# Starting the gate projections' line beside the merging of the first attention's groups

## The chip, the core and the metric

The kernel runs on one core of a Trainium2 chip: TensorE (PE, matmuls, with its weight loads PEld), VectorE (DVE), ScalarE (ACT), GpSimd (POOL) and SyncE (SP), whose queue issues nearly all DMAs. The engines run side by side, each in the order of its own program, and wait for each other by semaphores. The metric is the time of one execution on the device in microseconds.

## The reference

Two transformer blocks of width 1024 on 512 tokens. The change touches the first block alone. After a norm and a projection `z = h @ w_in`, split into parts, it computes

```
three groups of dilated window attention, each with its output, row maximum m_g and sum d_g
w_g = d_g * exp(m_g - max_g m_g);  o_a = sum(w_g * o_g) / sum(w_g)
y_a = (o_a * silu(g_a)) @ w_proj_a
o_b = rms_norm(scan forward + scan backward) * silu(g_b);  y_b = o_b @ w_proj_b
out = x + (sigmoid(zgate_a) * y_a + sigmoid(zgate_b) * y_b) @ w_out
```

The scans are gated linear recurrences over 16 chunks of 32 tokens, 8 heads. `g_a` has 512 columns and belongs to the merging. `g_b`, `zgate_b` and `zgate_a` have 1024 columns each; these three are the gate projections that the title speaks of. The second block's modulation (a product of two vectors with a 1024 x 6144 matrix for each of two layers) depends on nothing of the first block, and is computed inside it.

## The kernel before

All is float32. Each engine's order is the order in which the program text issues to it. A `Core` holds semaphores and PSUM banks; `settle` makes an engine wait for all that the core has issued so far, `step`, `landed` and `stored` count small steps, loads and stores. `products` issues for a list of products the weight loads (SP), the matmuls (PE) and the steps that empty the banks. `dense` is a projection on it: its weights come in chunks into a ring of two slots, and the first matmul of a chunk waits for the chunk. One matmul on float32 shows as two PE instructions in the trace.

`first_attention` projects and normalises q and k, runs `attention_heads`, and calls `merge_groups`. This brings the maxima and sums to rows of 8 partitions (L951), projects the attention's gate (`dense` with OFF_GA, Silu by ScalarE), runs a chain of small steps on VectorE (L967 to L983, one Exp by ScalarE), spreads the weights to 128 partitions by 12 matmuls (L987) that VectorE multiplies into the unnormalised outputs (L989), adds the groups and multiplies by the gate (L992 to L996), and projects with `w_proj_a`. `first_block` then stores the result (the spill, 2 MB), loads constants, and opens `beside(6)`: the first core keeps six banks, a second core gets two.

There `weave` asks three generators in turn for their next stage, until all are spent. `gated_recurrence` computes the lower bounds, qT and v before its first yield; then for each of two directions and two halves of the heads come a stage with the decays or transposes, two stages of products, and eight state rounds, each with two chunks (the matmuls of a state update at L1156, those of an output at L1180, the update by VectorE at L1171). `gate_products` computes 24 products of 128 columns, each in two halves of four matmuls (L1234). It has one weight buffer of 256 columns (two products, 1 MB) and one bank: the load of the next weights waits for the product before it, and each product waits for ScalarE's copy of the one before, which SP stores to DRAM (256 KB, L1242). `modulation` loads two vectors (the conditions), applies Silu, transposes, and then does 48 steps, each with a 1 MB load into its one slot (L1408) that waits for the step before (matmuls at L1426). Gate line and modulation take 49 calls of the weave each, the recurrence 46. All their loads and stores stand in SP's one queue in the order of the weave, and an SP instruction that waits holds back all behind it.

Of the kernel before, what the change touches and what calls it, by code (L numbers as in the profile page):

```python
# [449 lines left out]
            act.activation(out[:, t], x[:, t], ACT.Copy, scale=ss[:, t:t + 1]).then_inc(step.sem, step.one())  # L450


def rms_heads_by_stages(core, x, heads, n, gain, scale=1.0):


    dve, act = core.nc.vector, core.nc.scalar
    step, landed, stored = core.step, core.landed, core.stored
    with core.scope() as sb:
        sq = sb("squares", [P, heads, n])
        ss = sb("square_sums", [P, heads])  # L460
        core.settle(act)
        act.activation(sq[:, :, :], x, ACT.Square).then_inc(step.sem, step.one())
        yield True
        dve.wait_ge(step.sem, step.n)
        dve.tensor_reduce(ss[:, :], sq[:, :, :], AX.X, ALU.add).then_inc(step.sem, step.one())
        dve.wait_ge(step.sem, step.n)
        dve.tensor_scalar(ss[:, :], ss[:, :], 1.0 / n, EPS, ALU.mult, ALU.add).then_inc(step.sem, step.one())
        act.wait_ge(step.sem, step.n)
        act.activation(ss[:, :], ss[:, :], ACT.Sqrt).then_inc(step.sem, step.one())
        yield True  # L470
        dve.wait_ge(step.sem, step.n)
        dve.reciprocal(ss[:, :], ss[:, :]).then_inc(step.sem, step.one())
        if scale != 1.0:
            dve.wait_ge(step.sem, step.n)
            dve.tensor_scalar(ss[:, :], ss[:, :], scale, None, ALU.mult).then_inc(step.sem, step.one())
        dve.wait_ge(step.sem, step.n)
        if gain is not None:
            dve.wait_ge(core.landed.sem, core.landed.n)
        dve.tensor_tensor(x, x, bc(ss[:, :], n), ALU.mult).then_inc(step.sem, step.one())
        if gain is not None:  # L480
            dve.wait_ge(step.sem, step.n)
            dve.tensor_tensor(x, x, mid(gain, heads), ALU.mult).then_inc(step.sem, step.one())


def rms_heads(core, x, heads, n, gain, scale=1.0):

    for _ in rms_heads_by_stages(core, x, heads, n, gain, scale):
        pass


# [152 lines left out]
        products(core, 2 * NT, fill, take, turns, ready=True)  # L643


def first_attention(core, I, C, X, x_landed, hT, ya, scratch):

# [6 lines left out]
    with core.scope() as lasting:  # L656
# [4 lines left out]
        with core.scope() as sb:  # L661
# [47 lines left out]
            with core.weight_ring(512):  # L709
# [3 lines left out]
                with core.scope() as sb2:  # L713
                    x = [sb2("q_or_k", [P, NT, AW]) for _ in range(2)]
                    units = [(g, j) for g in range(NG) for j in range(2)]

                    def project(u):
                        g, j = units[u]
                        dense(core, hT, KT, SEQ, I["w_in"], (g * 3 + j) * AW, AW,
                              lambda e, tt, col, n, ps: copy(core, e, x[u % 2][:, tt, :], ps),  # L720
                              tiles=[(lambda k, tt=tt: own_tile(hT[:, k, :], g, tt)) for tt in range(NT)],
                              early=early if u == 0 else (), ready=u > 0)

                    def project_v(g):
                        if g:
                            tiles = [(lambda k, tt=tt: own_tile(hT[:, k, :], g, tt)) for tt in range(NT)]
                        else:
                            tiles = [(lambda k, a=a, b=b: hT[:, k, a:b]) for a, b in V0]
                        at = NG * NT + 1 - (NG - g) * NT if g else 0
                        dense(core, hT, KT, SEQ, I["w_in"], (g * 3 + 2) * AW, AW,  # L730
                              lambda e, tt, col, n, ps: copy(core, e, v[:ps.shape[0], at + tt, :], ps), tiles=tiles)

                    def norm(u):
                        g, j = units[u]
                        rms_heads(core, x[u % 2][:, :, :].rearrange("p t (h n) -> p (t h) n", n=HD), NQ, HD,
                                  gain[:, g, :] if j == 0 else None, HD ** -0.5 if j == 0 else 1.0)

                    def turn(u):
                        g, j = units[u]
                        if j:  # L740
                            transpose_tokens(core, x[u % 2], qkT[:, g, j], NT, C["ident"])
                            return

                        def fill(pe, i, bank):
                            for t in range(NT):
                                ins = pe.matmul(bank[:, t * P:t * P + P], x[u % 2][:, t, i * P:i * P + P],
                                                flip[:, :], start=True, stop=True)
                            return ins

                        products(core, PAIRS, fill, lambda e, i, bank: copy(core, e, qkT[:, g, j, i, :], bank[:, :]),  # L750
                                 turns)

                    project(0)
                    for u in range(len(units)):
                        norm(u)
                        if u + 1 < len(units):
                            project(u + 1)
                        else:
                            for g in range(NG):
                                project_v(g)  # L760
                        if u == 0:
                            bias_tiles()
                        turn(u)
            u = lasting("unnormalised", [P, PAIRS, NG, SEQ], side="right")
            with core.scope() as sb2:
                dve.wait_ge(bias_landed.sem, bias_landed.n)
                attention_heads(core, flip, sb2, qkT, v, bias, top, den, u)
        merge_groups(core, I, C, flip, lasting, hT, top, den, u,
                     ya[:, :, :].rearrange("p t (a n) -> p (t a) n", n=SEQ))

# [7 lines left out]
    return x.rearrange("p (t r) -> p r t", r=STRIDE)[:, tt, :]  # L780


def attention_heads(core, flip, sb, qkT, v, bias, top, den, u):


    nc = core.nc
# [3 lines left out]
            "scores_filled", "scores_taken", "max_ready", "exp_done", "transposed", "transposed_taken_v",  # L790
            "transposed_taken_s", "values_filled", "values_taken"))
    s = sb("scores", [P, 2, NT, SEQ])
    pT = sb("weightsT", [P, 2, NT, SEQ])
    low = sb("neg_max", [P, 2, NT, NG])
    s_bank, t_bank, o_bank = core.bank[0:3], core.bank[3:5], core.bank[5:8]

# [136 lines left out]

def merge_groups(core, I, C, flip, sb, hT, top, den, u, ya):

    nc = core.nc
    dve, act = nc.vector, nc.scalar
    step = core.step
    PAIRS = AH // 2
    oT = sb("attendedT", [P, PAIRS, SEQ])  # L940
# [18 lines left out]
                    bank[:AH, :].rearrange("p (r t) -> p r t", r=STRIDE))  # L959

    products(core, 2 * NG, fill, take, turns)
    with core.weight_ring(512):
        dense(core, hT, KT, SEQ, I["w_in"], OFF_GA, AW,
              lambda e, ct, t0, n, ps: e.activation(gate[:, ct, t0:t0 + n], ps, ACT.Silu),
              transposed=True, who=lambda i: "s")
        core.settle(dve)
        dve.tensor_tensor(best[:, :], m[:, 0], m[:, 1], ALU.max).then_inc(step.sem, step.one())  # L967
        dve.wait_ge(step.sem, step.n)
# [12 lines left out]
        dve.reciprocal(best[:, :], best[:, :]).then_inc(step.sem, step.one())  # L981
        dve.wait_ge(step.sem, step.n)
        dve.tensor_tensor(m[:, :, :], m[:, :, :], mid(best[:, :], NG), ALU.mult).then_inc(step.sem, step.one())  # L983

        def fill(pe, i, bank):
            c, g = i // NG, i % NG
            return pe.matmul(bank[:, :], pair[:, c, :], m[:, g, :], start=True, stop=True)  # L987

        products(core, PAIRS * NG, fill, lambda e, i, bank: e.tensor_tensor(  # L989
            u[:, i // NG, i % NG, :], u[:, i // NG, i % NG, :], bank[:, :], ALU.mult))  # L990
        core.settle(dve)
        dve.tensor_tensor(oT[:, :, :], u[:, :, 0, :], u[:, :, 1, :], ALU.add).then_inc(step.sem, step.one())  # L992
        dve.wait_ge(step.sem, step.n)
        dve.tensor_tensor(oT[:, :, :], oT[:, :, :], u[:, :, 2, :], ALU.add).then_inc(step.sem, step.one())
        dve.wait_ge(step.sem, step.n)
        dve.tensor_tensor(oT[:, :, :], oT[:, :, :], gate[:, :, :], ALU.mult).then_inc(step.sem, step.one())  # L996
        dense(core, oT, AW // P, SEQ, I["w_proj_a"], 0, D,
              lambda e, ct, t0, n, ps: copy(core, e, ya[:, ct, t0:t0 + n], ps), transposed=True, ready=False)


def log_decays(core, I, hT, bounds, z, k, d):
# [244 lines left out]
def first_block(core, I, C, X, x_landed, scratch, spill, gates, mod_dram):  # L1246
# [2 lines left out]
    step, landed, stored = core.step, core.landed, core.stored  # L1249
    with core.scope() as sb:  # L1250
        hT = sb("hT", [P, KT, SEQ])
        with core.scope() as sb2:
            ya = sb2("attention_out", [P, NT, D])
            first_attention(core, I, C, X, x_landed, hT, ya, scratch)
            core.store(spill, ya[:, :, :].rearrange("p t (a n) -> p (t a) n", n=SEQ))
        core.load(C["ones"][:, :, :], I["ones"].rearrange("d s t -> s d t"))
        with core.scope() as sb2:
            oT = sb2("recurrentT", [P, HH, SEQ])
            with core.beside(6) as other, other.scope() as beside:
                w, rows = beside("gate_weights", [P, KT, 2 * P]), beside("gate_rows", [P, SEQ])  # L1260
                weave(gated_recurrence(core, I, C, hT, oT, X[:, NT:NX, :].rearrange("p t (a b) -> p (t a) b", b=HB * P)),
                      gate_products(other, I, hT, w, rows, gates), modulation(other, I, C, mod_dram))

            branches_merged(core, I, C, X, oT, spill, gates)


def branches_merged(core, I, C, X, oT, spill, gates):
# [1954 lines left out]
```

## Time and profile before

| | us |
|---|---|
| median of three runs | 4846.86 |
| lowest, highest | 4832.71, 4848.53 |
| profiled execution | 4835.65 |
| its span | 4833.9 |
| TensorE busy | 3880.0 (80%) |
| VectorE busy | 1380.8 (29%) |
| ScalarE busy | 720.9 (15%) |
| mean granted TensorE clock | 0.882 |

The merging stands at 471 to 592 us of the span, the bounds, qT and v at 592 to 719, the woven rounds at 719 to 1381. A row of the timeline gives start, duration, engine, line, operation and tiles, and in brackets how long the engine had idled and who released it. A row that merges several instructions gives the first start and the time from there to the last end. The clock is a share of full speed: 1.00 is 2.4 GHz, 0.50 is 1.2 GHz.

### The profile page before, as it was taken

The page shows a single profiled execution, that of the slowest core. Times are in us where ns is not written, and L with a number is a line of the kernel's source. Part 1 is how long each engine was busy: PE and PEld are TensorE (multiplying, and loading weights), DVE is VectorE, ACT ScalarE, POOL GpSimd, SP SyncE. Part 2 cuts the span into 40 slices and gives each one's busy share as a digit, 9 for nine tenths or more (in the row PEclk, how much of TensorE's full clock was granted, in tenths as well). Part 3 has the DMA queues.
Part 4 walks back from the last instruction along what each step waited for, and adds up shares of the span by engine and source line. Part 5 has one row for each costly group of instructions (what it writes and reads, how often), then busy time and mean ns, then how long its engine had stood idle before and what let it go on. Part 6 is the DMA issues. An engine that isn't in the chain of part 4 may idle for free. (4 is left out here: it accounts for less than half of the span.)

```text
span 4833.9 us, 55527 instructions
## 1 busy us (share of the span) xinstructions
PE 3880.0 (80%) x23423; PEld 2353.0 (49%) x23423; DVE 1380.8 (29%) x2575; ACT 720.9 (15%) x1357; POOL 114.5 (2%) x88
## 2 busy tenths in 40 slices
PE   7997698989977875984799976887878678847776
PEld 4666266565533542853333324577777535522222
DVE  2313222213321077533100002245554324320000
ACT  1112001001011023311100001122222212110000
POOL 0000000000000000000111110000000000000000
PEclk9988799888889987996899998977888889969999
DMA  3100122332451100013799982000000100159999
GB/s 113 70 18 2 57 99 86 126 122 96 134 186 55 36 21 0 1 44 123 278 396 397 394 294 82 22 1 1 2 2 2 63 30 10 54 205 403 403 402 362
DMA packets 237723, 627.40 MB, mean 130 GB/s; under 512 B 39284, under 2 KB 87396, under 8 KB 230438
## 3 DMA queue, kind: packets, MB, share of 16 engines
q1 hardware_dynamic: 227430, 600.78, 33.2%
q0 software_dynamic: 10048, 23.07, 2.1%
q8 instruction: 188, 3.08, 0.3%
q14 instruction: 57, 0.47, 0.0%
HBM read 589.07 MB, written 34.75 MB: 129 GB/s over the span
## 5 line engine op out<-in xcount | busy, mean ns | idle before, releaser
L377 PE MATMUL bank<-weights_l,hT_l 128*128 128x512 f32 (+2 forms) x1824 | 607.9, 496 | 40.7 <-DMA weights_l<-in_w_in 20.5
L377 PEld LDWEIGHTS bank<-weights_l,hT_l 128*128 128x128 f32 x1824 | 388.1, 217 | 258.9 <-issue 176.7
L373 PE MATMUL bank<-hT_l,weights_l 128*128 128x512 f32 (+1 forms) x928 | 329.2, 518 | 39.2 <-DMA weights_l<-in_w_in 24.6
L1721 PE MATMUL bank<-expert_weights_l,expert_tokensT_l 128*32 128x512 f32 x3072 | 338.8, 597 | 11.0 <-DMA expert_weights_l<-in_moe_w 9.6
L1921 PE MATMUL bank<-expert_weights_l,expert_tokensT_l 128*64 128x512 f32 x1024 | 246.4, 629 | 86.2 <-DMA expert_weights_l<-in_moe_w 85.1
L373 PEld LDWEIGHTS bank<-hT_l,weights_l 128*128 128x128 f32 x928 | 179.0, 194 | 188.0 <-issue 164.5
L1234 PE MATMUL bank<-hT_l,gate_weights_r 128*128 128x512 f32 x384 | 223.3, 735 | 18.5 <-DMA gate_weights_r<-in_w_in 18.5
L1721 PEld LDWEIGHTS bank<-expert_weights_l,expert_tokensT_l 128*32 128x32 f32 x3072 | 107.4, 110 | 228.3 <-issue 221.8
L1921 PEld LDWEIGHTS bank<-expert_weights_l,expert_tokensT_l 128*64 128x64 f32 x1024 | 80.9, 143 | 241.4 <-issue 182.6
L1756 PE MATMUL bank<-expert_weights_l,rows 128*32 128x512 f32 x1536 | 167.9, 592 | 0.9 <-ACT rows L1796 0.9
L377 PE MATMUL bank<-weights_l,mixedT_l 128*128 128x512 f32 x320 | 142.0, 607 | 27.8 <-DMA weights_l<-in_ev_w_out 14.9
L1921 PE MATMUL bank<-expert_weights_l,hiddenT_l 128*64 128x512 f32 x512 | 116.9, 598 | 43.2 <-DMA expert_weights_l<-in_moe_w 43.2
L1234 PEld LDWEIGHTS bank<-hT_l,gate_weights_r 128*128 128x128 f32 x384 | 88.5, 242 | 122.5 <-issue 109.4
L1806 DVE TENSOR_TENSOR rows<-rows,bank 128x512 f32<-128x512 f32 x16 | 11.0, 688 | 368.5 <-ACT rows L1788 368.5
L1171 DVE SCALAR_TENSOR_TENSOR state_l<-state_l,exp_cumulative_l,bank 128x128 f32<-128x128 f32 x224 | 62.9, 343 | 186.1 <-PE bank L1180 185.3
L377 PEld LDWEIGHTS bank<-weights_l,mixedT_l 128*128 128x128 f32 x320 | 62.3, 195 | 106.3 <-issue 106.3
L2649 DVE TENSOR_TENSOR rows<-rows,bank 128x512 f32<-128x512 f32 x96 | 66.0, 688 | 146.6 <-PE bank L2640 141.6
L1756 PEld LDWEIGHTS bank<-expert_weights_l,rows 128*32 128x32 f32 x1536 | 53.1, 110 | 112.1 <-issue 111.0
L1984 DVE TENSOR_TENSOR hidden_l<-silu_l,bank 128x512 f32<-128x512 f32 x16 | 11.0, 688 | 329.3 <-PE bank L1921 329.3
L2300 PE MATMUL bank<-identity,scores_l 128*128 128x128 f32 (+1 forms) x704 | 98.9, 283 | 6.4 <-ACT scores_l L2286 6.4
L1604 POOL DMA_INDIRECT expert_rows_l<-normed_rows,row_numbers_l x16 | 15.3, 957 | 3721.3 <-DVE row_numbers_l L1600 3717.1
L2300 PEld LDWEIGHTS bank<-identity,scores_l 128*128 128x128 f32 (+1 forms) x704 | 91.6, 192 | 19.8 <-ACT scores_l L2286 10.4
(472 smaller groups left out, 5237.2 us busy)
## 6 DMA issues: line engine op xcount, KB each, us to landing
expert_weights_l<-in_moe_w SPq DMA_DIRECT2D x192, 2048.0 KB, 25.1
ada_weights_r<-in_ada_w SPq DMA_DIRECT2D x48, 1024.0 KB, 5.0
weights_l<-in_w_in SPq DMA_DIRECT2D x10, 2048.0 KB, 7.9
weights_l<-in_w_in SPq DMA_DIRECT2D x16, 1024.0 KB, 5.3
gate_weights_r<-in_w_in SPq DMA_DIRECT2D x12, 1024.0 KB, 6.3
weights_l<-in_od_w_in SPq DMA_DIRECT2D x7, 1024.0 KB, 5.4
gate<-gate_rows_r SPq DMA_DIRECT2D x24, 256.0 KB, 2.4
weights_l<-in_ev_w_in SPq DMA_DIRECT2D x3, 2048.0 KB, 10.8
```

The costliest lines, as they stand in the source:

```text
L373: ins = pe.matmul(bank[:n, :m], w_sb[:, k, s:s + n], xT[:, k, t:t + m], start=k == 0, stop=k == kt - 1)
L377: ins = pe.matmul(bank[:rows_of_tile(x), :n], x, w_sb[:, k, :n], start=k == 0, stop=k == kt - 1)
L1171: ins = dve.scalar_tensor_tensor(out=new[:, s], in0=old[:, s], scalar=cum[:, hh, c * CH + edge:c * CH + edge + 1], in1=kv_bank[i % 2][:, s ...
L1234: ins = pe.matmul(bank[:, :], w[:, k, s:s + P], hT[:, k, :], start=k == 0, stop=k == KT - 1)
L1604: pool.indirect_dma_start(out=rows[:, q, :], out_offset=None, in_=normed[w], in_offset=bass.IndirectOffsetOnAxis(ap=idx[:, q:q + 1], axis= ...
L1721: return pe.matmul(bank[q * STRIP:(q + 1) * STRIP, :], xs[:, k, e, g * STRIP:(g + 1) * STRIP], w[:, j, h * HALF:(h + 1) * HALF], start=k = ...
L1756: return pe.matmul(bank[q * STRIP:(q + 1) * STRIP, :], rows, w2[:, f % DEEP, m * HALF:(m + 1) * HALF], start=f == first, stop=f == last)
L1806: dve.tensor_tensor(hid, hid, w3_bank[:, :], ALU.mult)
L1921: ins = pe.matmul(bank[h * S:h * S + S, :], rows(k), ring[r][:, k % DEEP, h * HALF:(h + 1) * HALF], start=k == 0, stop=k == KT - 1)
L1984: dve.tensor_tensor(hid[:, e % 2, :], silu[:, e % 2, :], core.bank[2 + e % 2][:, :], ALU.mult) \
L2300: ins = pe.matmul(t_bank[m % 2][:b - a, i * P:i * P + P], s[:, n % R, a:b], core.ident[:, :], start=True, stop=True)
L2649: return e.tensor_tensor(dst[:, s, :], add[:, s, :], src, ALU.add)
```

## The change

`merge_groups` becomes a generator with six yields, and its chain is issued ahead of the attention gate's projection. `first_block` passes a function `merge` that opens `beside(6)`, begins `gate_products`, and asks it for two stages after each stage of the merging: twelve of its 49. The rest runs in the weave as before. The adds to attendedT are made per pair of heads inside the step that empties the bank. To make room, the squares of the q and k norms and the transposed attention weights lie in the memory of `attention_out`, and the gate's weight buffer is held from the block's start.

```diff
-    pT = sb("weightsT", [P, 2, NT, SEQ])
...
-        merge_groups(core, I, C, flip, lasting, hT, top, den, u,
-                     ya[:, :, :].rearrange("p t (a n) -> p (t a) n", n=SEQ))
+        merge(merge_groups(core, I, C, flip, lasting, hT, top, den, u,
+                           ya[:, :, :].rearrange("p t (a n) -> p (t a) n", n=SEQ)))
...
     products(core, 2 * NG, fill, take, turns)
+    yield True
     with core.weight_ring(512):
-        dense(core, hT, KT, SEQ, I["w_in"], OFF_GA, AW,
-              lambda e, ct, t0, n, ps: e.activation(gate[:, ct, t0:t0 + n], ps, ACT.Silu),
-              transposed=True, who=lambda i: "s")
         core.settle(dve)
...
         dve.tensor_tensor(m[:, :, :], m[:, :, :], mid(best[:, :], NG), ALU.mult).then_inc(step.sem, step.one())
-
+        yield True
+        dense(core, hT, KT, SEQ, I["w_in"], OFF_GA, AW,
+              lambda e, ct, t0, n, ps: e.activation(gate[:, ct, t0:t0 + n], ps, ACT.Silu),
+              transposed=True, who=lambda i: "s")
+        gated = core.emptied_s.n
+        yield True
+        yield True
...
-        products(core, PAIRS * NG, fill, lambda e, i, bank: e.tensor_tensor(
-            u[:, i // NG, i % NG, :], u[:, i // NG, i % NG, :], bank[:, :], ALU.mult))
-        core.settle(dve)
-        dve.tensor_tensor(oT[:, :, :], u[:, :, 0, :], u[:, :, 1, :], ALU.add).then_inc(step.sem, step.one())
...
+        def take(e, i, bank):
+            c, g = i // NG, i % NG
+            ins = e.tensor_tensor(u[:, c, g, :], u[:, c, g, :], bank[:, :], ALU.mult)
+            if g < NG - 1:
+                return ins
+            linked(e, core.link_v, ins)
+            linked(e, core.link_v, e.tensor_tensor(oT[:, c, :], u[:, c, 0, :], u[:, c, 1, :], ALU.add))
+            linked(e, core.link_v, e.tensor_tensor(oT[:, c, :], oT[:, c, :], u[:, c, 2, :], ALU.add))
+            return e.tensor_tensor(oT[:, c, :], oT[:, c, :], gate[:, c, :], ALU.mult)
+
+        pe.wait_ge(step.sem, step.n)
+        dve.wait_ge(core.emptied_s.sem, gated)
+        products(core, PAIRS * NG, fill, take, ready=True)
+        yield True
         dense(core, oT, AW // P, SEQ, I["w_proj_a"], 0, D,
               lambda e, ct, t0, n, ps: copy(core, e, ya[:, ct, t0:t0 + n], ps), transposed=True, ready=False)
+        yield True
...
+            def merge(stages):
+
+                other = both.enter_context(core.beside(6))
+                gate_line.append(gate_products(other, I, hT, w, rows, gates))
+                for _ in stages:
+                    for _ in range(2):
+                        next(gate_line[0], 0)
...
+            weave(gated_recurrence(core, I, C, hT, oT, X[:, NT:NX, :].rearrange("p t (a b) -> p (t a) b", b=HB * P)),
+                  gate_line[0], modulation(core.other, I, C, mod_dram))
```

TensorE from the transposes of the merging to the first weights of the recurrence, as it stands before. L951 are those transposes, L373 on `hT` is the attention gate's projection and later qT, L987 the spreading, L373 on `attendedT` the projection with w_proj_a.

```order
L951 MATMUL bank<-flip_l,den_l 8x128 x12
L373 MATMUL bank<-hT_l,weights_l 128x512 x32
L987 MATMUL bank<-max_rows_l,pair_rows_l 128x512 x12
L373 MATMUL bank<-attendedT_l,weights_l 128x512 x32
L373 MATMUL bank<-hT_l,weights_l 128x512 x64
```

The same place on TensorE in the changed kernel, where L1248 is the gate line (four to a half):

```order
L954 MATMUL bank<-flip_l,den_l 8x128 x12
L1248 MATMUL bank<-hT_l,gate_weights_r 128x512 x12
L373 MATMUL bank<-hT_l,weights_l 128x512 x32
L1248 MATMUL bank<-hT_l,gate_weights_r 128x512 x16
L994 MATMUL bank<-max_rows_l,pair_rows_l 128x512 x12
L1248 MATMUL bank<-hT_l,gate_weights_r 128x512 x8
L373 MATMUL bank<-attendedT_l,weights_l 128x512 x32
L1248 MATMUL bank<-hT_l,gate_weights_r 128x512 x8
L373 MATMUL bank<-hT_l,weights_l 128x512 x64
```

Eleven halves have moved ahead of qT; between the 16 in the third group lies the first change of gate weights, between the 8 behind the spreading the second.

SP's queue from the merging to the spill as it stands before, where the row with w_in is the attention gate's weights and the last row the spill:

```order
L140 DMA pair_rows_l<-in_pair_rows 8x512
L323 DMA weights_l<-in_w_in 128x8x512
L323 DMA weights_l<-in_w_proj_a 128x4x512 x2
L149 DMA attention_outT<-attention_out_l 128x4096
L140 DMA ones<-in_ones 128x2x128
```

The same place on SP in the changed kernel, where L1256 are the stores of the gate line's products:

```order
L140 DMA pair_rows_l<-in_pair_rows 8x512
L323 DMA gate_weights_r<-in_w_in 128x8x256
L1256 DMA gate<-gate_rows_r 128x512
L323 DMA weights_l<-in_w_in 128x8x512
L1256 DMA gate<-gate_rows_r 128x512
L323 DMA gate_weights_r<-in_w_in 128x8x256
L1256 DMA gate<-gate_rows_r 128x512 x2
L323 DMA gate_weights_r<-in_w_in 128x8x256
L323 DMA weights_l<-in_w_proj_a 128x4x512 x2
L1256 DMA gate<-gate_rows_r 128x512
L149 DMA attention_outT<-attention_out_l 128x4096
```

Each of the three weight loads of the merging, and the spill, now stands behind a store that waits for a product and its copy.

SP's queue behind the last weights of v in the changed kernel; before, the rows of the conditions stood behind one load of gate weights and no store:

```order
L1256 DMA gate<-gate_rows_r 128x512
L323 DMA gate_weights_r<-in_w_in 128x8x256
L140 DMA conditions_r<-in_c 8x128
L140 DMA conditions_r<-in_c_ctx 8x128
L1430 DMA ada_weights_r<-in_ada_w 128x2048
L1436 DMA bias_then_mod_r<-in_ada_b 2x512 x4
L323 DMA weights_l<-in_w_in 128x8x256 x4
```

The store of the sixth product has come ahead of the conditions, and with it its wait for the half that TensorE does behind v.

## Rows read from the trace of the kernel before

**Rows 1.** Timeline of PE, from the merging to the first decays.

```profile
477.53 2.78 PE L951 MATMUL bank<-flip_l,den_l 128*8 128x128 f32 x24
...
489.50 29.79 PE L373 MATMUL bank<-hT_l,weights_l 128*128 128x512 f32 x64 [9.19 <-DMA weights_l<-in_w_in]
...
533.17 20.84 PE L987 MATMUL bank<-max_rows_l,pair_rows_l 8*128 8x512 f32 x24 [13.87 <-DVE max_rows_l L983]
561.97 29.41 PE L373 MATMUL bank<-attendedT_l,weights_l 128*128 128x512 f32 x64 [7.96 <-DVE attendedT_l L996]
...
606.78 56.64 PE L373 MATMUL bank<-hT_l,weights_l 128*128 128x512 f32 x128 [15.40 <-DMA weights_l<-in_w_in]
...
689.80 28.87 PE L377 MATMUL bank<-weights_l,hT_l 128*128 128x256 f32 x133
...
731.91 28.38 PE L377 MATMUL bank<-weights_l,hT_l 128*128 128x256 f32 x121 [10.26 <-DMA weights_l<-in_w_in]
```

**Rows 2.** Timeline of SP's queue: start, and time to the last issue's end.

```profile
471.35 0.29 SPq L140 DMA_DIRECT2D pair_rows_l<-in_pair_rows  x1
...
481.56 0.37 SPq L323 DMA_DIRECT2D weights_l<-in_w_in  x1
...
592.09 0.34 SPq L149 DMA_DIRECT2D attention_outT<-attention_out_l  x1
...
692.24 1.02 SPq L140 DMA_DIRECT2D conditions_r<-in_c  x1
...
722.12 0.36 SPq L1408 DMA_DIRECT2D ada_weights_r<-in_ada_w  x1
...
723.73 38.47 SPq L323 DMA_DIRECT2D weights_l<-in_w_in  x4
```

**Rows 3.** Busy times and granted clock of two stretches of the merging.

```profile
core 0: us, PE busy (x) PEld busy (x) DVE busy (x) ACT busy (x) POOL busy (x), PEclk, DMA share, GB/s
...
479.00:480.50 1.50, 1.31 (x13) 0.89 (x10) 1.02 (x1) 0.34 (x2) 0.00 (x0) 1.00 0.00 0
...
533.00:555.00 22.00, 20.84 (x24) 7.80 (x24) 8.40 (x14) 0.00 (x0) 0.00 (x0) 0.50 0.00 0
```

**Rows 4.** DMA issues in the rounds: count, size, median us to landing.

```profile
ada_weights_r<-in_ada_w SPq DMA_DIRECT2D x48, 1024.0 KB, 5.0
gate_weights_r<-in_w_in SPq DMA_DIRECT2D x12, 1024.0 KB, 6.3
```

**Rows 5.** Timelines of DVE and ACT: one product of the spreading, one copy.

```profile
535.37 0.69 DVE L989 TENSOR_TENSOR unnormalised_l<-unnormalised_l,bank 128x512 f32<-128x512 f32 x1 [2.26 <-PE bank L987]
...
1345.76 0.59 ACT L1240 COPY gate_rows_r<-bank 128x512 f32<-128x512 f32 x1 [14.47 <-PE bank L1234]
```

**Rows 6.** Timeline of PE in the last head's state rounds and behind them.

```profile
1260.53 3.84 PE L1146 MATMUL bank<-keys_then_scoresT_l,values_l 128*128 128x128 f32 x32 [0.88 <-DVE rows L1138]
...
1268.33 5.38 PE L1234 MATMUL bank<-hT_l,gate_weights_r 128*128 128x512 f32 x8
...
1304.72 1.04 PE L1426 MATMUL bank<-ada_weights_r,conditionsT_r 128*2 128x512 f32 x8
...
1309.88 2.07 PE L1156 MATMUL bank<-values_l,rows 32*128 32x128 f32 x8 [2.03 <-DVE state_l L1171]
1311.88 1.92 PE L1180 MATMUL bank<-queries_scaled_l,state_l 128*128 128x32 f32 x8
...
1340.23 1.97 PE L1180 MATMUL bank<-queries_scaled_l,state_l 128*128 128x32 f32 x16
1342.04 3.68 PE L1234 MATMUL bank<-hT_l,gate_weights_r 128*128 128x512 f32 x8
...
1377.28 1.04 PE L1426 MATMUL bank<-ada_weights_r,conditionsT_r 128*2 128x512 f32 x8 [1.52 <-DMA ada_weights_r<-in_ada_w]
```

**Rows 7.** Busy times and granted clock of two stretches in those rounds.

```profile
1309.90:1313.60 3.70, 3.70 (x16) 3.48 (x17) 1.12 (x4) 0.00 (x0) 0.00 (x0) 0.50 0.94 312
...
1324.00:1326.60 2.60, 2.60 (x5) 1.21 (x5) 1.12 (x4) 0.00 (x0) 0.00 (x0) 0.50 0.01 3
```

More of the change, by code:

```diff
@@ L450, in rms_tokens, with rms_heads_by_stages @@
             act.activation(out[:, t], x[:, t], ACT.Copy, scale=ss[:, t:t + 1]).then_inc(step.sem, step.one())
-def rms_heads_by_stages(core, x, heads, n, gain, scale=1.0):
+def rms_heads_by_stages(core, x, heads, n, gain, scale=1.0, sq=None):
     dve, act = core.nc.vector, core.nc.scalar
@@ L458, in rms_heads_by_stages @@
     with core.scope() as sb:
-        sq = sb("squares", [P, heads, n])
+        if sq is None:
+            sq = sb("squares", [P, heads, n])[:, :, :]
         ss = sb("square_sums", [P, heads])
         core.settle(act)
-        act.activation(sq[:, :, :], x, ACT.Square).then_inc(step.sem, step.one())
+        act.activation(sq, x, ACT.Square).then_inc(step.sem, step.one())
         yield True
         dve.wait_ge(step.sem, step.n)
-        dve.tensor_reduce(ss[:, :], sq[:, :, :], AX.X, ALU.add).then_inc(step.sem, step.one())
+        dve.tensor_reduce(ss[:, :], sq, AX.X, ALU.add).then_inc(step.sem, step.one())
         dve.wait_ge(step.sem, step.n)
@@ L482, in rms_heads_by_stages, with rms_heads @@
             dve.tensor_tensor(x, x, mid(gain, heads), ALU.mult).then_inc(step.sem, step.one())
-def rms_heads(core, x, heads, n, gain, scale=1.0):
-    for _ in rms_heads_by_stages(core, x, heads, n, gain, scale):
+def rms_heads(core, x, heads, n, gain, scale=1.0, sq=None):
+    for _ in rms_heads_by_stages(core, x, heads, n, gain, scale, sq):
         pass
@@ L643, in first_norm, with first_attention @@
         products(core, 2 * NT, fill, take, turns, ready=True)
-def first_attention(core, I, C, X, x_landed, hT, ya, scratch):
+def first_attention(core, I, C, X, x_landed, hT, ya, scratch, merge):
     nc = core.nc
@@ L735, in norm @@
                         rms_heads(core, x[u % 2][:, :, :].rearrange("p t (h n) -> p (t h) n", n=HD), NQ, HD,
-                                  gain[:, g, :] if j == 0 else None, HD ** -0.5 if j == 0 else 1.0)
+                                  gain[:, g, :] if j == 0 else None, HD ** -0.5 if j == 0 else 1.0,
+                                  ya[:, 0:NT // 2, :].rearrange("p t (a n) -> p (t a) n", n=HD))
                     def turn(u):
@@ L766, in first_attention @@
                 dve.wait_ge(bias_landed.sem, bias_landed.n)
-                attention_heads(core, flip, sb2, qkT, v, bias, top, den, u)
-        merge_groups(core, I, C, flip, lasting, hT, top, den, u,
-                     ya[:, :, :].rearrange("p t (a n) -> p (t a) n", n=SEQ))
+                attention_heads(core, flip, sb2, qkT, v, bias, top, den, u,
+                                ya[:, :, :].rearrange("p (h t) (a n) -> p h (t a) n", h=2, n=SEQ))
+        merge(merge_groups(core, I, C, flip, lasting, hT, top, den, u,
+                           ya[:, :, :].rearrange("p t (a n) -> p (t a) n", n=SEQ)))
 V0 = ((0, 64), (64, 192), (192, 320), (320, 448), (448, 512))
@@ L780, in own_tile, with attention_heads @@
     return x.rearrange("p (t r) -> p r t", r=STRIDE)[:, tt, :]
-def attention_heads(core, flip, sb, qkT, v, bias, top, den, u):
+def attention_heads(core, flip, sb, qkT, v, bias, top, den, u, pT):
     nc = core.nc
@@ L936, in merge_groups @@
     nc = core.nc
-    dve, act = nc.vector, nc.scalar
+    pe, dve, act = nc.tensor, nc.vector, nc.scalar
     step = core.step
@@ L987, in fill @@
             return pe.matmul(bank[:, :], pair[:, c, :], m[:, g, :], start=True, stop=True)
-        products(core, PAIRS * NG, fill, lambda e, i, bank: e.tensor_tensor(
-            u[:, i // NG, i % NG, :], u[:, i // NG, i % NG, :], bank[:, :], ALU.mult))
-        core.settle(dve)
-        dve.tensor_tensor(oT[:, :, :], u[:, :, 0, :], u[:, :, 1, :], ALU.add).then_inc(step.sem, step.one())
[L993 to L996, printed above, removed]
+        def take(e, i, bank):
[11 more added lines that the diff above has]
+        yield True
         dense(core, oT, AW // P, SEQ, I["w_proj_a"], 0, D,
               lambda e, ct, t0, n, ps: copy(core, e, ya[:, ct, t0:t0 + n], ps), transposed=True, ready=False)
+        yield True
 def log_decays(core, I, hT, bounds, z, k, d):
@@ L1251, in first_block @@
         hT = sb("hT", [P, KT, SEQ])
[L1252 to L1264, printed above, removed]
+        with core.other.scope() as right, ExitStack() as both:
+            w, rows = right("gate_weights", [P, KT, 2 * P]), right("gate_rows", [P, SEQ])
+            gate_line = []
+            def merge(stages):
[4 more added lines that the diff above has]
+                        next(gate_line[0], 0)
+            with core.scope() as sb2:
+                ya = sb2("attention_out", [P, NT, D])
+                first_attention(core, I, C, X, x_landed, hT, ya, scratch, merge)
+                core.store(spill, ya[:, :, :].rearrange("p t (a n) -> p (t a) n", n=SEQ))
+            core.load(C["ones"][:, :, :], I["ones"].rearrange("d s t -> s d t"))
+            oT = sb("recurrentT", [P, HH, SEQ])
+            weave(gated_recurrence(core, I, C, hT, oT, X[:, NT:NX, :].rearrange("p t (a b) -> p (t a) b", b=HB * P)),
+                  gate_line[0], modulation(core.other, I, C, mod_dram))
+        branches_merged(core, I, C, X, oT, spill, gates)
 def branches_merged(core, I, C, X, oT, spill, gates):
```

## The prediction

> **What bounds the kernel now.** I read the page's engine table and slices first (TensorE busy 80% of 4833.9 us), then the timeline of each engine around the merging of the groups, then the granted clock stretch by stretch, then the rounds of the recurrence, since the gate's line ends there. The reader is to see two different things. From 471 to 607 us TensorE is the engine all wait for, and it has four holes: it waits 9.2 us for the 2 MB of the attention gate's weights, 13.9 us for VectorE's chain on 8 rows, 8.0 us for the three adds and products that make attendedT, and 15.4 us for the spill, the constants and the next weights [rows 1]. From 804 to 1378 us three lines take turns on TensorE in rounds: a step of the recurrence, half a gate product, a step of the modulation. There TensorE is nearly always busy, but its clock falls in the recurrence's small matmuls and rises again only inside a gate half [rows 6, 7].
>
> **What the change does to the order.** Twelve of the gate line's 49 stages are issued during the merging: five whole products p0 to p4 and the first half of p5. The second half of p5 stands in the first round, behind v. Each product is 16 instructions of 0.43 us, a half 3.4 us (3.68 with its tail [rows 6]). A restart after a hole costs about 2.1 more: the 64 instructions of each projection took 29.79 and 29.41, and 64 x 0.43 is 27.5 [rows 1]. The other edits (squares and transposed weights placed in attention_out's memory) add no instruction and I price them at nothing: the same settles stood there before.
>
> **Merging, step by step.** Times are on the clock of the profiled run.
> - p0 starts when the transposes end, 480.3 [rows 1]; its weights were issued behind the pair rows at about 471.9 and land 6.3 later [rows 4]. The clock was full at that moment [rows 3]: p0 ends 487.2. VectorE's chain, 13 us from about 481.5, runs beside it and is over at 494.6.
> - The gate's 2 MB load now stands in SP's queue behind p0's store, which waits for ScalarE's copy (0.59 and about 0.25 of signals [rows 5]). It is issued at 488.5 instead of 481.56 [rows 2]; it took 7.9 before, and 256 KB go ahead of it: 497.0. TensorE does p1's first half meanwhile (488.1 to 491.5) and then waits 5.5. The projection runs 497.0 to 526.8, 7.5 later than before.
> - p1's second half: 530.2. Only then can p2's weights be asked for, since the line has one weight buffer: copy, store, load at 531.4, landed 537.7. Nothing else is queued on TensorE before p2: a hole of 7.5. p2 with a cold start 9.0, its copy 0.85 (one bank), p3's first half 3.4: 551.0.
> - The 12 products that spread the weights: before, 20.84 us at a granted clock of 0.50 though TensorE was busy 95% [rows 1, 3]. Now they begin at full clock; I take the first four at 0.85 and eight at 1.7, 17.1 in all. Bounds: VectorE's 24 instructions of 0.69 [rows 5], 16.6 plus signals, with TensorE free after 10.3; and 20.8. End 568.1, VectorE's last product 3 later.
> - p3's second half (cold, 5.6), copy, store, p4's weights asked for at 574.9, landed 581.2; p4's first half 5.6: 586.8. The two loads of w_proj_a, which before landed long ahead, now follow p4's weights in the queue and land about then. The last projection starts 586.8 instead of 561.97 and takes 27.5: it ends 614.3 instead of 591.4. **+22.9**; with the spreading at VectorE's pace and no cold starts about +13, with it all at half clock +27.
>
> **After the merging.** p4's second half and p5's first fill the hole before the recurrence for nothing on TensorE. But the store of p4 stands before the spill in SP's queue and waits for 3.4 of matmuls and a copy. The spill was issued 0.7 after the projection [rows 1, 2] and now 4.7 after it, and the constants, the next weights and the first matmul hang on it: **+4.0** (bounds +3.5 and +5).
>
> **The first round.** v ended at 718.7. The conditions had been asked for at 692.24, so the ada load went out at 722.12, the decays' weights at 723.73, and TensorE resumed at 731.91 [rows 1, 2]. Now p5's store waits for p5's second half behind v (3.4 and a copy), the next gate weights go out 4.7 after v, and the conditions only after them. Lying behind that 1 MB they land about 11 after v; Silu, transposition and copy take at most the 3.4 that stood there before, I take 1.6. The ada load goes out 12.6 after v instead of 3.4: **+9.2**. If the 4 KB overtake the 1 MB they land 2 us after their issue (pair rows 471.35, matmuls 473.3): +6.5.
>
> **Rounds.** Rounds 2 to 37 keep a gate half each and its place against the loads: 0. From round 38 (the eight state rounds of the last head, then four of the modulation alone) there is none.
> - State rounds. Before, 1260.53 to 1342.04: 81.5 us. Without the dense half nothing raises the clock: at 0.50 the matmuls of one state update take 2.07 and those of one output 1.92, and from 1324.00 to 1326.60, with a gate half running, the clock still stood at 0.50 [rows 6, 7]. So 7.8 (the first, still at full clock, 1260.53 to 1268.33) + 6 x 2 x (2.07 + 1.92) + 3.8 (last) + 7 modulation steps + 2.0 (the wait for VectorE, which adds the modulation's bias, in the row of 1309.88). A modulation step took 1.04 at full clock and is not seen at half; bounds 1.04 and 2.1, I take 2.0, as all other forms double. 75.5: **-6.0** (bounds -13 and 0).
> - Tail. Before, 1342.04 to 1378.3. Now one step, then four of a load (5.0 [rows 4]) and 2.0: 30.2 instead of 36.3, **-6.1** (bounds -10.5 and -4).
>
> **Sum.** +22.9 + 4.0 + 9.2 - 6.0 - 6.1 = **+24.0**. The profiled execution took 4835.65, 1.75 of it around its span, so 4859.7 on its terms. It is 11 us faster than the median of the three runs (4832.7 to 4848.5); against that median, 4870.9, and I predict 4870. A difference under 0.3% (14.5 us) can't be told from none here.
>
> **A rule against one term.** The stretch 1309.90 to 1313.60 shows TensorE 100% busy at 0.50 [rows 7], and the spreading 95% busy at the same clock [rows 3]. The Trainium skill, "TensorE: Matmul & The Clock Gate", Part 1, says that "the default state is throttled, and activity releases the throttle". By busy time alone that would bring the gateless rounds back to full clock, which is the first rival; these two stretches speak against it, short as the first is.
>
> **Rivals.**
> - Warm rounds: the clock stays full in rounds 38 to 49. Then a round is bound by the ada load, 5.0 + 1.04 = 6.1: 7.8 + 1.0 + 7 x 6.1 = 51.5 for the state rounds (-30), 25.4 for the tail (-10.9). Sum -5: 4842, no change. For it: the gate half behind the last state round ran 3.68, at full clock [rows 6]. Against it: [rows 7]. Chance 0.12.
> - Cheap front: the spreading runs at VectorE's pace, no hole is long enough for a cold start, the conditions overtake: +13 + 4 + 6.5 - 12 = +11, 4858, no change that can be told. For it: the clock is full when p0 begins, and dense work now stands on both sides of most holes. Against: holes of 5.5, 7.5 and 6.3 remain, and the projection behind the hole of 9.2 paid a cold start [rows 1]. Chance 0.16.
> - Faster: both together, with the place in rounds 38 to 49. The moved halves really come off a line that TensorE bounds: +13 + 4 + 6.5 - 41 = -17, 4830. It decides if a gateless round takes under 7.5 us: eight rounds at 10.2 give back at least 21, the tail 9. Chance 0.07.
> - That VectorE's chain is not hidden after all would change nothing in the sum: it is over at 494.6, before the projection even has its weights.
> - Forecast as worked out, 0.65.
>
> **How the numbers follow.** Slower is the forecast's 0.65 and 0.03 of the cheap front (its part above +14.5): 0.68. No change is the rest of the cheap front, 0.13, and 0.11 of the warm rounds: 0.24. Faster is 0.07 and 0.01 of the warm rounds: 0.08. The forecast's own bounds, merging +13 to +27, then +13.2, rounds and tail -8 to -20, give +6 to +32: 4853 to 4879 from the median. The low end goes down to 4842, for the warm rounds and for runs as fast as the profiled one; the high end to 4885, for a spill and a first round that cost more than taken.
>
> **What would show it.** In the changed profile: VectorE's chain under p0 (about 481 to 495) right; idle before the attention gate's projection near 5 us, and TensorE waits on the gate's weights of 6 to 8 us before p2 and p4; w_proj_a's projection ending 13 to 27 later; the spill 4 to 5 after it instead of 0.7; the gap after v from 13 to about 22; granted clock near 0.5 and rounds of 9 to 10 us in the last eight state rounds. Wrong if those rounds take 6 to 7 us, or if the projection ends within 10 us of where it did.

## The result and the profile after

The changed kernel takes 4862.41 us (median of 16 runs, 4852.12 to 4872.87), the kernel before 4845.72 (median of 16). The ratio is 1.0038, 95% interval 1.0027 to 1.0048: by it 18 us slower, 13 to 23. The profiled spans are 4852.8 and 4833.9, 18.9 apart. Read off the two timelines of TensorE:

| mark | before | after | difference so far | this step |
|---|---|---|---|---|
| last transposes end | 480.31 | 478.62 | -1.7 | -1.7 |
| w_proj_a's projection ends | 591.38 | 612.63 | +21.3 | +22.9 |
| first matmul of qT | 606.78 | 631.40 | +24.6 | +3.4 |
| v ends | 718.67 | 743.71 | +25.0 | +0.4 |
| decays begin | 731.91 | 766.32 | +34.4 | +9.4 |
| last head's state rounds begin | 1260.53 | 1295.78 | +35.3 | +0.8 |
| last state round ends | 1342.20 | 1367.33 | +25.1 | -10.1 |
| last modulation step ends | 1378.32 | 1398.33 | +20.0 | -5.1 |
| span ends | 4833.9 | 4852.8 | +18.9 | -1.1 |

The timeline of TensorE after, against [rows 1]; L1248 is the gate line (8 instructions to a half), L994 the spreading:

```profile
475.84 2.78 PE L954 MATMUL bank<-flip_l,den_l 128*8 128x128 f32 x24
478.56 7.13 PE L1248 MATMUL bank<-hT_l,gate_weights_r 128*128 128x512 f32 x16
486.46 3.67 PE L1248 MATMUL bank<-hT_l,gate_weights_r 128*128 128x512 f32 x8 [0.77 <-ACT gate_rows_r L1254]
495.51 29.27 PE L373 MATMUL bank<-hT_l,weights_l 128*128 128x512 f32 x64 [5.38 <-DMA weights_l<-in_w_in]
...
535.00 9.40 PE L1248 MATMUL bank<-hT_l,gate_weights_r 128*128 128x512 f32 x16 [6.78 <-DMA gate_weights_r<-in_w_in]
...
548.77 16.45 PE L994 MATMUL bank<-max_rows_l,pair_rows_l 8*128 8x512 f32 x24
...
579.03 6.14 PE L1248 MATMUL bank<-hT_l,gate_weights_r 128*128 128x512 f32 x8 [7.62 <-DMA gate_weights_r<-in_w_in]
585.00 27.63 PE L373 MATMUL bank<-attendedT_l,weights_l 128*128 128x512 f32 x64
...
631.40 8.99 PE L373 MATMUL bank<-hT_l,weights_l 128*128 128x512 f32 x16 [10.89 <-DMA weights_l<-in_w_in]
...
755.71 0.29 PE L400 MATMUL bank<-identity,conditions_r 16*128 16x16 f32 x1 [8.57 <-ACT conditions_r L1414]
766.32 58.15 PE L377 MATMUL bank<-weights_l,hT_l 128*128 128x256 f32 x256 [10.32 <-DMA weights_l<-in_w_in]
```

The holes of 13.87 for VectorE and 7.96 for attendedT are gone. In their place stand three waits for weights, 5.38, 6.78 and 7.62, and nine halves of gate matmuls. SP's queue tells why, against [rows 2]; the second column is the time to the issue's end:

```profile
486.40 0.34 SPq L1256 DMA_DIRECT2D gate<-gate_rows_r  x1
486.80 0.43 SPq L323 DMA_DIRECT2D weights_l<-in_w_in  x1
...
616.72 0.34 SPq L1256 DMA_DIRECT2D gate<-gate_rows_r  x1
617.21 0.34 SPq L149 DMA_DIRECT2D attention_outT<-attention_out_l  x1
623.73 0.38 SPq L140 DMA_DIRECT2D ones<-in_ones  x1
626.03 1.01 SPq L323 DMA_DIRECT2D weights_l<-in_w_in  x2
...
747.79 0.34 SPq L1256 DMA_DIRECT2D gate<-gate_rows_r  x1
748.17 0.43 SPq L323 DMA_DIRECT2D gate_weights_r<-in_w_in  x1
748.78 0.48 SPq L140 DMA_DIRECT2D conditions_r<-in_c  x1
756.47 0.36 SPq L1430 DMA_DIRECT2D ada_weights_r<-in_ada_w  x1
```

The attention gate's weights and the spill go out right behind a gate product's store, which had to wait for that product; the conditions go out behind such a store and 1 MB of gate weights.

The state rounds of the last head after, against [rows 6], and the granted clock in them, against [rows 7] (columns of the second: window, its length, busy time and count of PE, PEld, DVE, ACT, POOL, then PEclk, DMA share, GB/s):

```profile
1295.78 3.84 PE L1160 MATMUL bank<-keys_then_scoresT_l,values_l 128*128 128x128 f32 x32 [0.87 <-DVE rows L1152]
...
1312.75 1.89 PE L1448 MATMUL bank<-ada_weights_r,conditionsT_r 128*2 128x512 f32 x8
1314.57 2.07 PE L1170 MATMUL bank<-values_l,rows 32*128 32x128 f32 x8
1316.57 1.92 PE L1194 MATMUL bank<-queries_scaled_l,state_l 128*128 128x32 f32 x8
1318.41 2.07 PE L1170 MATMUL bank<-values_l,rows 32*128 32x128 f32 x8
...
1363.71 3.62 PE L1194 MATMUL bank<-queries_scaled_l,state_l 128*128 128x32 f32 x16
...
1375.99 1.89 PE L1448 MATMUL bank<-ada_weights_r,conditionsT_r 128*2 128x512 f32 x8 [5.20 <-DMA ada_weights_r<-in_ada_w]
```

```profile
1305.00:1342.00 37.00, 36.43 (x156) 28.79 (x152) 10.78 (x34) 0.00 (x0) 0.00 (x0) 0.50 0.34 114
```

Without the dense half TensorE is still busy 98% of the time, at half clock.

### The profile page after: what moved, and what is told of

Read it like the earlier page. It is cut to its first block and busy times, and to the rows that moved or that the text cites. A ratio compares the mean times of both kernels' runs of the same rounds, so it can differ in the third digit from the quotient of the medians.

```text
span 4852.8 us, 55534 instructions
## 1 busy us (share of the span) xinstructions
PE 3882.2 (80%) x23423; PEld 2358.7 (49%) x23423; DVE 1380.6 (28%) x2584; ACT 720.9 (15%) x1357; POOL 114.7 (2%) x88
## 5 line engine op out<-in xcount | busy, mean ns | idle before, releaser
L373 PE MATMUL bank<-hT_l,weights_l 128*128 128x512 f32 (+1 forms) x928 | 327.5, 516 | 30.9 <-DMA weights_l<-in_w_in 16.3
L373 PEld LDWEIGHTS bank<-hT_l,weights_l 128*128 128x128 f32 x928 | 178.6, 193 | 179.1 <-issue 147.1
L1248 PE MATMUL bank<-hT_l,gate_weights_r 128*128 128x512 f32 x384 | 221.3, 731 | 29.6 <-DMA gate_weights_r<-in_w_in 27.3
L1248 PEld LDWEIGHTS bank<-hT_l,gate_weights_r 128*128 128x128 f32 x384 | 87.1, 237 | 137.7 <-issue 107.3
L2322 PEld LDWEIGHTS bank<-identity,scores_l 128*128 128x128 f32 (+1 forms) x704 | 91.1, 191 | 19.6 <-ACT scores_l L2308 10.4
## 6 DMA issues: line engine op xcount, KB each, us to landing
weights_l<-in_ev_w_in SPq DMA_DIRECT2D x3, 2048.0 KB, 10.4
```

The lines of the kernel that those rows point to most:

```text
L373: ins = pe.matmul(bank[:n, :m], w_sb[:, k, s:s + n], xT[:, k, t:t + m], start=k == 0, stop=k == kt - 1)
L1248: ins = pe.matmul(bank[:, :], w[:, k, s:s + P], hT[:, k, :], start=k == 0, stop=k == KT - 1)
L2322: ins = pe.matmul(t_bank[m % 2][:b - a, i * P:i * P + P], s[:, n % R, a:b], core.ident[:, :], start=True, stop=True)
```

## The experiments

Each ratio is against runs of the kernel before on the same chip. "Merging" is from the last transposes' end to the end of w_proj_a's projection (111.1 before, 134.0 after); "rounds" is from the first transposes of the keys to the last modulation step's end (581.5 before, 566.5 after).

**The chain alone moved.** The merging asks the gate line for no stage; all else is as changed.

```diff
                 for _ in stages:
-                    for _ in range(2):
-                        next(gate_line[0], 0)
+                    pass
```

> The changed kernel, but no stage of the gate line is asked for during the merging: the chain ahead of the attention gate's projection and the fused adds stay, the gate line begins in the first round as before. Theory (the loss comes from the loads, stores and matmuls of the gate line in the merging): the projection starts near 488 as before, the hole of 13.9 is gone, the spreading begins at full clock (16.5 instead of 20.8), the hole of 8.0 shrinks to about 3; w_proj_a's projection ends about 22 before the kernel before's, the spill 0.7 after it, the gap after v is 13 again, the last rounds as before: about 4812 of span, 22 faster than before and 40 faster than the changed kernel. Rival (the reordering of the chain itself, or the fused adds, costs): no gain over before, 4830 or more.

4809.27 us, ratio 0.9944 (0.993 to 0.9957): faster than before. On TensorE:

```profile
474.12 2.78 PE L954 MATMUL bank<-flip_l,den_l 128*8 128x128 f32 x24
485.92 29.85 PE L373 MATMUL bank<-hT_l,weights_l 128*128 128x512 f32 x64 [9.02 <-DMA weights_l<-in_w_in]
515.70 15.71 PE L994 MATMUL bank<-max_rows_l,pair_rows_l 8*128 8x512 f32 x24
534.78 29.30 PE L373 MATMUL bank<-attendedT_l,weights_l 128*128 128x512 f32 x64 [3.37 <-DVE attendedT_l L1004]
```

The chain runs beside the wait of 9.02 and the projection, and the spreading follows without a wait. Merging takes 87.2: the chain's move and the adds per pair are worth -23.9, the twelve stages cost +46.8 on top. The stages also cost 4.1 between the projection and qT and 10.2 behind v, and give back 17.5 in the rounds (584.0 here, 566.5 after). 46.8 + 4.1 + 10.2 - 17.5 is 43.6, the difference of the spans (4809.2 and 4852.8); what differs ahead of the merging and behind the rounds, +1.7 and -1.9, cancels.

**The gate's weights kept.** The second and third loads of the line are left out, and the products that should read them use the first columns again.

```diff
-        if n:
+        if n and n not in (2, 4):
             sp.wait_ge(summed.sem, n)
-        weight_load(w[:, :, :], I["w_in"], KT, off + c, W)(sp)...
+        if n not in (2, 4):
+            weight_load(w[:, :, :], I["w_in"], KT, off + c, W)(sp)...
```

> The changed kernel without the second and third load of gate weights: products p2 to p5 use the first weights, so two loads of 1 MB are left out and four products are of the wrong columns. Theory (one weight buffer opens two holes of 7 us in the merging, each with a cold start behind it): p2 starts about 1 us after p1 instead of 6.8, p4 about 1 us after p3, w_proj_a's projection ends 12 to 15 earlier than in the changed kernel, limited at the end by w_proj_a's own loads. Rival (the holes only take the place of other waits, such as VectorE's adds to attendedT): the projection ends less than 5 earlier.

4842.68 us, ratio 1.0009 (0.9998 to 1.002). On TensorE around the spreading:

```profile
522.93 3.60 PE L1249 MATMUL bank<-hT_l,gate_weights_r 128*128 128x512 f32 x8
527.29 7.11 PE L1249 MATMUL bank<-hT_l,gate_weights_r 128*128 128x512 f32 x16 [0.77 <-ACT gate_rows_r L1255]
...
538.76 18.37 PE L994 MATMUL bank<-max_rows_l,pair_rows_l 8*128 8x512 f32 x24
...
569.82 27.70 PE L373 MATMUL bank<-attendedT_l,weights_l 128*128 128x512 f32 x64 [2.29 <-DMA weights_l<-in_w_proj_a]
```

Both waits are gone and merging takes 120.7 instead of 134.0. The line's single weight buffer costs 13.3 us here, more than half of the +22.9. A second buffer was not tried: it would still have to load the 2 MB that this run leaves out.

**The spill ahead of the sixth product.** Ten stages in the merging; three follow the spill's store.

```diff
-                for _ in stages:
-                    for _ in range(2):
+                for i, _ in enumerate(stages):
+                    for _ in range(2 if i < 5 else 0):
                         next(gate_line[0], 0)
...
                 core.store(spill, ...)
+                for _ in range(3):
+                    next(gate_line[0], 0)
```

> The changed kernel with the two stages behind w_proj_a's projection, and one more, asked for after the spill's store instead of before it; so the sixth product's second half, its store and the next gate weights come before the recurrence and not behind v. Theory (SP's queue holds back the spill by 4.0 and the conditions by 9.2): the spill is issued 0.7 after the projection, the gap after v is near 13 instead of 22.6; against them the constants and first weights queue behind 1 MB more, 1 to 3. Together 10 to 13 faster than the changed kernel. Rival (these waits are hidden behind others, the loads behind them bound anyway): less than 4 faster.

4866.17 us, ratio 1.0063 (1.0046 to 1.008): no gain. Both waits moved as expected. The spill went out 0.7 behind the projection (613.19), and the gap behind v fell from 22.6 to 13.5. But the constants and the next weights now stood behind p5's store and 1 MB of gate weights on SP. That store waited for ScalarE's copy, and the copy for TensorE, which ended p5 at 623.78 (the first row is ScalarE's, the others are SP's queue):

```profile
623.81 0.59 ACT L1254 COPY gate_rows_r<-bank 128x512 f32<-128x512 f32 x1 [7.29 <-PE bank L1248]
...
616.55 8.19 SPq L1256 DMA_DIRECT2D gate<-gate_rows_r  x2
624.78 0.44 SPq L323 DMA_DIRECT2D gate_weights_r<-in_w_in  x1
625.83 0.39 SPq L140 DMA_DIRECT2D ones<-in_ones  x1
631.21 0.99 SPq L323 DMA_DIRECT2D weights_l<-in_w_in  x2
```

The constants (ones) went out 2.1 later than in the changed kernel, and the next weights, which wait for them to land, 5.38 behind them instead of 2.30. The first matmul of qT came at 636.83 instead of 631.40: the wait moved one place on. And the rounds took 575.0 instead of 566.5, the line standing one stage further on against the recurrence. The same view of TensorE's waits in the rounds (us in total, times, longest), first of the changed kernel, then of this one:

```profile
PE bank L1448 <- DMA ada_weights_r<-in_ada_w: 23.2, 7, 5.2
PE bank L1248 <- DMA gate_weights_r<-in_w_in: 12.9, 5, 2.8
```

```profile
PE bank L1450 <- DMA ada_weights_r<-in_ada_w: 27.8, 10, 5.0
PE bank L1248 <- DMA gate_weights_r<-in_w_in: 16.4, 7, 3.2
```

Of the 8.5, 4.6 are waits for the modulation's weights and 3.5 for the gate's.

**A dense half back in each gateless round.** The changed kernel, with eight extra halves after the line's last product; nothing reads their bank.

```diff
+    for i in range(8):
+        yield True
...
+        for k in range(DEEP):
+            pe.matmul(bank[:, :], w[:, k, 0:P], hT[:, k, :], ...)
```

> The changed kernel with eight further halves of a gate product in the eight state rounds that have none, computed into the gate's bank and never read: 64 more matmul instructions, nothing else. Theory (without a dense half these rounds run at half clock, so a half there costs little): the clock rises again in each round, a round takes about 10.3 instead of 9.5, together 6 to 9 slower than the changed kernel over these rounds. Rival (a half costs its own 3.5 us of TensorE and more at half clock): 28 to 40 slower.

4876.27 us, ratio 1.0076 (1.006 to 1.0091). The state rounds take 81.9 instead of 71.55, a little over the 6 to 9 more that were expected. Seven of the eight halves stand in them (the eighth starts where the last round ends) and cost 10.4; with the eighth, up to the last modulation step, it is 11.2, 1.4 each. A round:

```profile
1316.59 5.38 PE L1262 MATMUL bank<-hT_l,gate_weights_r 128*128 128x512 f32 x8
1321.90 1.04 PE L1454 MATMUL bank<-ada_weights_r,conditionsT_r 128*2 128x512 f32 x8
1322.87 1.15 PE L1170 MATMUL bank<-values_l,rows 32*128 32x128 f32 x8
1323.95 1.08 PE L1194 MATMUL bank<-queries_scaled_l,state_l 128*128 128x32 f32 x8
```

```profile
1306.00:1344.00 38.00, 38.00 (x167) 20.49 (x167) 6.99 (x25) 0.00 (x0) 0.00 (x0) 0.82 0.24 83
```

With the half in it the clock is at 0.82 and the update and output take 1.15 and 1.08; without it, 2.07 and 1.92 at 0.50. The half lasts 5.38, and the rest of the round is about 4.5 shorter for it: 10.36 from start to start instead of 9.51. The rest of the 10.4 is about 2 at the two ends of the stretch and about 2 in a wait of 2.03 for VectorE, which the kernel before has too (0.27 in the changed kernel). This is what taking the halves out gives back, and what the rival had put at 28 to 40.

**The chain alone, its projection's weights ahead.** As the first experiment, with the attention gate's 2 MB asked for ahead of the transposes.

```diff
-    products(core, 2 * NG, fill, take, turns)
-    yield True
     with core.weight_ring(512):
+        early = prefetch(core, KT, I["w_in"], OFF_GA, AW)
+        products(core, 2 * NG, fill, take, turns)
+        yield True
...
-              transposed=True, who=lambda i: "s")
+              transposed=True, who=lambda i: "s", early=early)
```

> As the chain-only kernel (no stage of the gate line during the merging), and the attention gate's 2 MB load is issued ahead of the transposes, behind the pair rows, instead of behind them. Theory (the 9.0 us hole before that projection is the load alone, and VectorE's chain then runs under the projection instead of under the load): the projection starts within 1.5 us of the transposes' end, all behind it comes 7 to 9 earlier, about 4801 of span, 32 faster than before. Rival (the transposes or the chain are late next, or the projection's clock or the later loads take it back): less than 4 gained over the chain-only kernel.

4804.41 us, ratio 0.9938 (0.9924 to 0.9952). The projection follows the transposes directly, and merging takes 77.7 instead of 87.2:

```profile
470.94 3.21 PE L954 MATMUL bank<-flip_l,den_l 128*8 128x128 f32 x24
474.07 27.73 PE L373 MATMUL bank<-hT_l,weights_l 128*128 128x512 f32 x64
501.74 16.74 PE L995 MATMUL bank<-max_rows_l,pair_rows_l 8*128 8x512 f32 x24
```

It beats both kernels. Against the chain alone the intervals overlap; only the profile tells them apart.

**The changed kernel, that load ahead of p0's store.** The same prefetch, placed behind the transposes.

> The changed kernel with the attention gate's 2 MB load issued ahead of the first product's store instead of behind it; all twelve stages of the gate line stay. Theory (that load waits in SP's queue for a product and its copy): the hole of 5.4 before the projection goes to about 0, all up to the spill comes 5 to 6 earlier. Rival (the load would not land earlier, or the two loads share bandwidth so that p0 waits instead): less than 2 earlier.

4850.36 us, ratio 1.0026 (1.0016 to 1.0037). The hole of 5.38 is gone, merging takes 127.0 instead of 134.0:

```profile
486.57 3.67 PE L1249 MATMUL bank<-hT_l,gate_weights_r 128*128 128x512 f32 x8 [0.77 <-ACT gate_rows_r L1255]
490.08 27.63 PE L373 MATMUL bank<-hT_l,weights_l 128*128 128x512 f32 x64
```

So the hole was the place in the queue. The interval overlaps that of the changed kernel, so the gain is the profile's alone, and in its merging alone: the profiled span is 4859.6, since this execution took 14.5 us longer behind the rounds, where the two kernels are the same.

**The chain alone and one stage.** The merging asks for the first stage only: the first weight load, and no matmul.

> As the chain-only kernel, but one stage of the gate line (its first weight load, no matmul) is asked for in the merging, so that every later stage stands one round earlier against the recurrence and the modulation. Theory (the place of the gate's loads and of its last half against the rounds costs, as the kernel with the spill first suggested): merging as in the chain-only kernel, v to decays about 13 to 17, the rounds from the first decays' transposes to the last modulation step 3 to 10 longer than the 584.0 there. Rival (only the number of halves counts): within 2 of 584.0 or shorter.

One run, 4818.1 us, without an interval. The rounds take 595.1 against 584.0 with the chain alone, more than was expected. TensorE's waits in them, first of the chain alone, then of this kernel:

```profile
PE bank L1248 <- DMA gate_weights_r<-in_w_in: 19.1, 7, 6.9
...
PE bank L1447 <- DMA ada_weights_r<-in_ada_w: 4.7, 4, 1.3
```

```profile
PE bank L1248 <- DMA gate_weights_r<-in_w_in: 24.7, 10, 4.6
...
PE bank L1448 <- DMA ada_weights_r<-in_ada_w: 11.8, 6, 5.0
```

5.6 and 7.1 more, less 1.6 in the wait for the next direction's weights, make the 11. As in the third experiment, a shift by one stage lengthens the waits for loads. One place is plain: the last modulation step has no gate half ahead of it any more and waits 4.96 instead of 1.33. The other waits were not followed round by round.

## Why the prediction was right, and which term was off

It said 4870, range 4842 to 4885, slower at 0.68. The measurement is 4862.4, and slower.

- Merging: +22.9 foretold, +22.9 measured. Its parts agree too: waits of 5.5 and 7.5 for the attention gate's and p2's weights were 5.38 and 6.78, the one for p4's, put at 6 to 8, was 7.62, the spreading's 17.1 was 16.45. VectorE's chain ended at 493.0 (494.6 foretold), ahead of the projection's start. That the sums agree to a tenth is luck: counted from the transposes' end, the spreading was over 1.2 earlier than foretold, and p3's second and p4's first half took 1.2 longer. The kept weights and the early load take two of the causes away one by one, and the time with them: 13.3 and 7.0.
- After the merging: +4.0 foretold, the spill went out 3.9 later relative to the projection; 0.5 of it came back before qT.
- First round: +9.2 foretold, +9.4 measured. ScalarE had the conditions at 754.05, 10.3 after v (11 foretold): the 4 KB did not overtake the 1 MB. The spill-first kernel has the conditions out early, and the gap is back at 13.5.
- Tail: -6.1 foretold, -5.1 measured; a step comes every 6.8 us, a load's wait of about 5 and 1.89 of matmuls at half clock.
- The mis-sized term is the state rounds: -6.0 foretold, -10.1 measured, inside its bounds. The half clock was right (0.50), the rows added up were not. A modulation step, which I took at 2.0 because no row showed it at half clock, stands for 1.82 from start to start (1312.75 to 1314.57), and a pair of update and output for 3.85 (1314.57 to 1318.41 and its like) instead of 3.99: a row's duration runs into the next one's start. Seven and twelve times, that is 3.0 us; the first of the seven steps, not yet at half clock all through, gives 0.4 more. The wait for VectorE was 0.27 (at 1337.78) and not 2.0; a wait of 1.2 for the modulation's weights (at 1342.86) came in its place.
- Rounds 2 to 37 were put at 0, and the stretch from the decays to the last head came out at +0.8. By the program the zero hangs on the number twelve: the gate line loads weights every four stages, so twelve stages leave the loads in the rounds where they were. The two kernels that stand one stage further on lost 8.5 and 11 us in the rounds.
- The other differences, -1.7 ahead of the merging and -1.1 behind the rounds, are no larger than what varies from execution to execution: over the kernels run here the last transposes end between 474 and 481, and the stretch behind the rounds, the same in all, takes 3445 to 3469. The memory moves do stand ahead of the merging, and no run parts them from this variation.

Of the rivals, warm rounds fell to the row at 0.50 over 37 us and to the dense halves' 1.4 us each, and the faster case with them. The cheap front came near the pace of the spreading by luck (16.45 against VectorE's 16.6): TensorE was busy all through it, and VectorE waited for TensorE, 1.02 us before its last product. The three holes stayed, and the conditions did not overtake. The Trainium skill, "TensorE: Matmul & The Clock Gate", Part 1, says that "the default state is throttled, and activity releases the throttle". Taken by busy time, this trace does not agree: TensorE was 98% busy from 1305 to 1342, and the granted clock stayed at 0.50.

What I did not see is that the change is two: the chain's move gains 24 in the merging, the stages cost nearly twice as much there (46.8). I had priced the sum alone. That the memory moves cost nothing was not tried by itself; the chain alone contains them and is faster.

## What to carry to other kernels

Price the parts of a change apart: a chain that moves under a wait that is there anyway is a gain, and work put into the same place has to earn its own. Work on a line that waits in an in-order queue brings its stores' waits to every load behind it, and a single buffer turns each reload into a hole where nothing else is queued. Dense work between small matmuls may cost about a quarter of its duration (here 1.4 of 5.4 us) when the rest runs at a higher clock for it, so taking it away gives back as little. And look where a moved line's loads fall afterwards: twelve stages, three of its load periods, left them in place here (+0.8), one stage more did not; 8 or 16 stages were not tried.

## What was not expected of the hardware

- The spreading's matmuls, entered at full clock, take 16.45 us in the changed kernel and 20.84 in the one before, where they begin at half. TensorE was busy without a break from 548.80 to 565.00 after, and the clock still came down: 1.00 until 552.8, 0.50 from 554.8, a mean of 0.64. The prediction had taken this, but no row had shown it.
- The place of the gate line against the recurrence is worth 8 to 11 us for one stage (one profile each), nearly all of it in waits for loads, though the rounds hold one gate half less.
